# w_ada units of a decoder block at other places in the weight stream

### Which function is being tuned?

```python
mod = (silu(c) @ w_ada + b_ada)[:, None, :]
shift_m, scale_m, gate_m, shift_f, scale_f, gate_f = jnp.split(mod, 6, axis=-1)
h = rmsnorm(x, g_pre_mix) * (1 + scale_m) + shift_m
z = h @ w_in
(q_lat, kv_lat, k_rope, gq, gk, gv, g_lr, g_og, gate_a, gate_b) = jnp.split(z, IN_OFFSETS, axis=-1)
y_a = mla_branch(...) @ w_branch_a           # softmax attention, 8 heads
y_b = gla_branch(...) @ w_branch_b           # gated linear attention, 4 heads
merged = sigmoid(gate_a) * y_a + sigmoid(gate_b) * y_b
x = x + gate_m * rmsnorm(merged @ w_mix_out, g_post_mix)
h = rmsnorm(x, g_pre_ffn) * (1 + scale_f) + shift_f
f = conv_ffn(h, w_ffn_up, conv_w, conv_b, w_ffn_down)    # w_ffn_up 2048 x 11264
return x + gate_f * rmsnorm(f, g_post_ffn)
```

### What was edited?

- FFN: in each of the first eight groups the four loads of w_ada stand after the units 9, 11, 13 and 15 of the group's 16 instead of 3, 7, 11 and 15, and VectorE adds them after it has made w_lo of units 7, 9, 11 and 13 instead of 7, 9, 15 and 17 (a split at index j makes unit j + 2).
- Schedule of the pairs: two units a pair from k = 43 to 53 (before: one to k = 51) and from k = 64 to 79 (before: one for k = 65 to 77), 32 units after k = 82 to 110 and none later (before: 64 from k = 80 to 129). Block 3 is read before block 2 (`ADA_ORDER`), so its columns are taken at k = 56.
- og_s, the split of the linear-attention output that branch b multiplies, is made beside pairs 94 to 97, which are in branch a, one quarter a pair, instead of after the last pair of branch a.
- Start: three units of w_ada and the constants are loaded ahead of x, `positions` has its own semaphore, and VectorE makes the rotary angles after two units of w_ada instead of before the first.
- Linear attention: the scale 1/16 goes into the exponentials, GpSimd clears `suf`, and the gate's pre-activation and the first level come one pair earlier.

```diff
 MLA = at_pair("gk", 1, 8)
-GLA = MLA + 12
-OUT = MLA + 22
-ROWS = OUT + 14
+GLA = MLA + 11
+OUT = MLA + 21
+ROWS = OUT + 17
 FFN = at_pair("ffn")
...
 BANKS = 4
-GATE_BANKS = ((7, 4), (6, 5))
+GATE_BANKS = (7, 4)
...
         n[k] = 2 if k % 2 == 0 or k == 15 else 1
-    for k in list(range(33, MLA + 9)) + list(range(OUT, ROWS - 1)):
+    for k in range(33, MLA):
         n[k] = 1
-    for k in list(range(ROWS + 1, ROWS + 25)) + list(range(ROWS + 27, ROWS + 51)):
-        n[k] = 2 if k % 3 == 0 else 1
-    assert sum(n[:31]) == 48 and sum(n[31:ROWS]) == 32
-    assert sum(n[ROWS:ROWS + 25]) == 32 and sum(n[ROWS + 25:]) == 32
+    for k in list(range(MLA, GLA)) + list(range(OUT, OUT + 16)):
+        n[k] = 2
+    for k in range(ROWS + 1, ROWS + 30):
+        n[k] = 2 if k in (ROWS + 3, ROWS + 6, ROWS + 9) else 1
+    assert [sum(n[:31]), sum(n[31:GLA]), sum(n[GLA:ROWS]), sum(n[ROWS:])] == [48, 32, 32, 32]
     return n
...
 ADA_BEFORE = [16 + sum(ADA_AT[:k]) for k in range(FFN)]
-MOD_3 = ROWS + 26
-MOD_4 = FFN - 2
+MOD_3 = GLA + 2
+MOD_4 = ROWS + 31
+ADA_ORDER = (0, 1, 3, 2, 4, 5)
...
                     kt, half = a % ADA_BLOCK // 2, a % 2
-                    c0 = a // ADA_BLOCK * D + half * AC
+                    c0 = ADA_ORDER[a // ADA_BLOCK] * D + half * AC
                     sp.dma_start(ada[:, r], w_ada[kt * P:(kt + 1) * P, c0:c0 + AC]).then_inc(ada_loaded[r], 16)
...
                 small(rows[dst0:dst0 + n, 0, :], as_rows(v), first_rows_loaded)
+            sp.dma_start(fixed[:], const_f).then_inc(const_loaded, 16)
+            for a in range(3):
+                load_ada(a)
+            sp.dma_start(pos_i[:], positions[0:1, :].to_broadcast([P, S])).then_inc(pos_loaded, 16)
             sp.dma_start(x_tok[:], x[0].rearrange("(t p) d -> p t d", p=P)).then_inc(x_loaded, 16)
-            sp.dma_start(fixed[:], const_f).then_inc(const_loaded, 16)
-            sp.dma_start(pos_i[:], positions[0:1, :].to_broadcast([P, S])).then_inc(const_loaded, 16)
-            for a in range(12):
+            for a in range(3, 14):
                 load_ada(a)
             load_pair(0)
-            for a in range(12, 16):
+            for a in range(14, 16):
                 load_ada(a)
...
                                   two_kt(w_ffn_up, 256 * j, part * FF + UC * g))
-                        if with_ada and j in (3, 7):
-                            n = 2 * part + j // 4
+                        if with_ada and 8 * part + j in (9, 11, 13, 15):
+                            n = (j - 1) // 2
                             sp.wait_ge(ada_used, a0 + 4 * g + n)
...
                     pe.wait_ge(gate_pre, 8)
+                    pe.wait_ge(ctx_lo, H)
                     pe.wait_ge(tile_empty, START[PAIRS[MLA][0]][0] + 2)
...
                     gla_norm_sum((n - 3) // 2)
+                if k == MOD_3:
+                    pe.wait_ge(gate_pre, 8)
+                    mod_columns(4, 3 * ADA_BLOCK)
                 if k == ROWS:
...
                     pe.wait_ge(post_loaded, 16 * 5)
-                    gate_rows(3 * ADA_BLOCK, brow_m)
-                if k == MOD_3:
+                    gate_rows(4 * ADA_BLOCK, brow_m)
+                if k == MOD_4:
                     pe.wait_ge(gg_ready, 1)
-                    mod_columns(4, 4 * ADA_BLOCK)
-                if k == MOD_4:
                     mod_columns(5, 5 * ADA_BLOCK)
...
                 d0, d1 = halves(dec, h)
-                A(d1, halves(pre, h)[1], ACT.Exp)
-                A(d0, halves(suf, h)[0], ACT.Exp).then_inc(dec_ready, 1)
+                A(d1, halves(pre, h)[1], ACT.Exp, scale=1.0 / TAU)
+                A(d0, halves(suf, h)[0], ACT.Exp, scale=1.0 / TAU).then_inc(dec_ready, 1)
...
                     exps(h)
-                if k == MLA + 11:
+                if k == GLA:
                     gate_exp()
-                if k == MLA + 12:
                     gate_log()
...
                     A(og[:], og[:], ACT.Silu).then_inc(og_silu, 1)
-                if kind == "ba" and g == 3 and last:
+                q = k - at_pair("ba") - 1
+                if 0 <= q < 4:
                     act.wait_ge(og_gated, 4)
                     act.wait_ge(tile_ready, first_tile("ba"))
-                    for q in range(4):
-                        A(og_s[:, 4 * q:4 * q + 4, 0], o_gla[:, 4 * q:4 * q + 4], ACT.Copy).then_inc(og_hi, 1)
+                    A(og_s[:, 4 * q:4 * q + 4, 0], o_gla[:, 4 * q:4 * q + 4], ACT.Copy).then_inc(og_hi, 1)
                 if kind == "bb" and last:
...
-            dve.wait_ge(const_loaded, 2 * 16)
-            chain(V.tensor_copy(pos_f[:], pos_i[:]))
-            chain(V.tensor_scalar(ang[:], pos_f[:], inv_freq[:, 0:1], None, ALU.mult))
...
-            V.tensor_scalar(red[:], red[:], 3.1415925, -3.1415925, ALU.min, ALU.max).then_inc(angle_ready, 1)
+            def angles():
+                dve.wait_ge(const_loaded, 16)
+                dve.wait_ge(pos_loaded, 16)
+                chain(V.tensor_copy(pos_f[:], pos_i[:]))
+                chain(V.tensor_scalar(ang[:], pos_f[:], inv_freq[:, 0:1], None, ALU.mult))
...
+                V.tensor_scalar(red[:], red[:], 3.1415925, -3.1415925, ALU.min, ALU.max).then_inc(angle_ready, 1)
...
                     ft = 4 * n + i
-                    V.tensor_scalar(suf[:, ft], ps[:, GATE_BANKS[n][i // 2], (i % 2) * S:(i % 2 + 1) * S],
+                    V.tensor_scalar(suf[:, ft], ps[:, GATE_BANKS[i // 2], (i % 2) * S:(i % 2 + 1) * S],
                                     vec[:, V_BGLA + ft:V_BGLA + ft + 1], None, ALU.add).then_inc(gate_pre, 1)
...
                 dve.wait_ge(gate_soft, 1)
-                chain(V.scalar_tensor_tensor(pre[:], suf[:], 0.0, dec[:], ALU.min, ALU.subtract))
-                V.tensor_scalar(pre[:], pre[:], 1.0 / TAU, None, ALU.mult)
-                V.memset(suf[:], 0.0).then_inc(decay_ready, 1)
-                dve.wait_ge(decay_ready, 1)
+                V.scalar_tensor_tensor(pre[:], suf[:], 0.0, dec[:], ALU.min, ALU.subtract).then_inc(pre_ready, 1)
+                dve.wait_ge(pre_ready, 1)
...
             for a in range(16):
-                if a == 4:
+                if a == 2:
+                    angles()
+                if a == 8:
                     dve.wait_ge(rms_x, 1)
...
                 if kind == "ba" and last:
-                    if g == 0:
-                        for q in range(4):
-                            dve.wait_ge(og_gated, q + 1)
                     for b in range(2):
...
                         V.tensor_tensor(dst, two_tiles((t0 + b) % BANKS), dst, ALU.mult).then_inc(tile_empty, 1)
-                    if g == 3:
-                        for q in range(4):
-                            dve.wait_ge(og_hi, q + 1)
-                            ks = slice(4 * q, 4 * q + 4)
-                            V.tensor_tensor(og_s[:, ks, 1], o_gla[:, ks], og_s[:, ks, 0].bitcast(F32), ALU.subtract)\
-                                .then_inc(og_lo, 1)
+                q = k - at_pair("ba") - 1
+                if 0 <= q < 4:
+                    dve.wait_ge(og_hi, q + 1)
+                    ks = slice(4 * q, 4 * q + 4)
+                    V.tensor_tensor(og_s[:, ks, 1], o_gla[:, ks], og_s[:, ks, 0].bitcast(F32), ALU.subtract)\
+                        .then_inc(og_lo, 1)
                 if kind == "bb" and last:
...
                         split_at(u0 + 8 * part, j, g, 16)
-                        if with_ada and j in (5, 7):
-                            n = 2 * part + (j - 5) // 2
+                        if with_ada and part == 0 and j in (5, 7, 9):
+                            n = (j - 5) // 2
                             ada_unit(a0 + 4 * g + n, 3, 2 * g + n // 2, n % 2, 16 * (a0 // RING + 4 * g + n + 1))
...
                         split_at(u0 + 8 * part, j, g, 16)
+                    if with_ada and part == 0:
+                        ada_unit(a0 + 4 * g + 3, 3, 2 * g + 1, 1, 16 * (a0 // RING + 4 * g + 4))
                     taps(part, 1)
...
             nc.gpsimd.memset(attn1[:], 0.0).then_inc(attn_zero, 1)
+            pool.wait_ge(pre_ready, 1)
+            nc.gpsimd.memset(suf[:], 0.0).then_inc(decay_ready, 1)
             pool.wait_ge(mod_psum, 6)
```

More of the change, by code:

```diff
@@ L286, in build @@
         first_rows_loaded, masks_loaded = sem("first_rows_loaded"), sem("masks_loaded")
+        pos_loaded = sem("pos_loaded")
         gate_w_loaded, post_loaded, x_again_loaded = sem("gate_w_loaded"), sem("post_loaded"), sem("x_again_loaded")
@@ L305, in build @@
         recip_x, attn_zero, suffix_ready = sem("recip_x"), sem("attn_zero"), sem("suffix_ready")
+        pre_ready = sem("pre_ready")
         h_ready, h_hi, h_lo = sem("h_ready"), sem("h_hi"), sem("h_lo")
@@ L698, in gate_preact @@
                 else:
-                    pe.wait_ge(pt_copied, H)
-                    pe.wait_ge(ctx_lo, H)
+                    pe.wait_ge(gate_pre, 4)
                 for i in range(4):
                     ft = 4 * n + i
```

(27 more changed lines are left out.)

### What does the profiler show before the change?

One profiled execution on the slowest core, in us unless ns is written; L12 is line 12 of the kernel. 1 busy time (PEld: TensorE's weight loads), 2 busy tenths in 40 slices (PEclk: granted clock), 3 DMA queues, 4 the chain that ended last, 5 costly groups with the idle time before them and its releaser, 6 DMA issues.

```text
span 1829.5 us, 29229 instructions
## 1 busy us (share of the span) xinstructions
PE 1658.2 (91%) x11650; PEld 1548.2 (85%) x11650; DVE 1131.3 (62%) x1285; ACT 819.7 (45%) x1053; POOL 3.7 (0%) x9
## 2 busy tenths in 40 slices
PE   1999999998999999899969797878878999999997
PEld 1899998788999799898858797878778899788886
DVE  5677867657845587768755564555556566444444
ACT  4457775555444443334434333343434454333432
POOL 0000000000000000000000000000000000000000
PEclk8899999998999899899979898989898999999999
DMA  8899977642367598679843445454544656455553
GB/s 290 274 326 337 322 236 228 219 153 93 109 207 246 178 318 312 228 247 344 324 160 116 173 171 197 165 210 148 197 171 173 191 187 195 163 193 192 194 187 138
DMA packets 196857, 389.31 MB, mean 213 GB/s; under 512 B 18445, under 2 KB 31503, under 8 KB 196007
## 3 DMA queue, kind: packets, MB, share of 16 engines
q1 hardware_dynamic: 196775, 388.17, 62.3%
HBM read 386.02 MB, written 2.10 MB: 212 GB/s over the span
## 4 chain that ended last, share of the span: by engine, by line
PE 71%; DVE 9%; DMA 7%; issue 5%; ACT 5%; SPq 1%; DVEq 0%; ACTq 0%
PE ps L544 14%; PE ps L546 14%; PE ps L548 14%; PE ps L573 7%; PE ps L571 7%; PE ps L572 7%; DMA raw<-in_w_ffn_up 6%; ACT w_hi L890 3%; DVE w_lo L1232 3%; PE ps L730 2%; DVE acc L1266 2%; DVE acc L1255 1%; DMA ada<-in_w_ada 1%; DVE conv_v L1626 1%; DVE hid_f L1639 1%
## 5 line engine op out<-in xcount | busy, mean ns | idle before, releaser
L1232 DVE TENSOR_TENSOR w_lo<-raw,w_hi 128x1024 fp32r<-128x1024 f32 x530 | 627.1, 1222 | 615.6 <-ACT w_hi L890 614.0
L890 ACT ACTIVATE w_hi<-raw 128x1024 fp32r<-128x1024 f32 x530 | 536.1, 1052 | 843.5 <-PE ps L548 449.0
L544 PE MATMUL ps<-h2t,w_hi 128*128 128x256 f32 x1408 | 409.9, 291 | 42.4 <-DVE w_lo L1232 42.4
L546 PE MATMUL ps<-h2t,w_hi 128*128 128x256 f32 x1408 | 406.1, 288 | 0.0
L548 PE MATMUL ps<-h2t,w_lo 128*128 128x256 f32 x1408 | 405.4, 288 | 0.0
L544 PE MATMUL ps<-ht,w_hi 128*128 128x256 f32 x1152 | 327.7, 284 | 5.8 <-DVE ht L1314 4.0
L546 PE MATMUL ps<-ht,w_hi 128*128 128x256 f32 x1152 | 323.9, 281 | 0.0
L548 PE MATMUL ps<-ht,w_lo 128*128 128x256 f32 x1152 | 323.8, 281 | 0.0
L544 PEld LDWEIGHTS ps<-h2t,w_hi 128*128 128x128 f32 x1408 | 281.1, 200 | 44.2 <-issue 43.4
L546 PEld LDWEIGHTS ps<-h2t,w_hi 128*128 128x128 f32 x1408 | 281.4, 200 | 0.0
L548 PEld LDWEIGHTS ps<-h2t,w_lo 128*128 128x128 f32 x1408 | 280.3, 199 | 0.0
(11 more groups left out here) (260 smaller groups left out, 1997.1 us busy)
## 6 DMA issues: line engine op xcount, KB each, us to landing
ada<-in_w_ada SPq DMA_DIRECT2D x192, 512.0 KB, 6.7
raw<-in_w_ffn_up SPq DMA_DIRECT2D x176, 512.0 KB, 5.8
raw<-in_w_in SPq DMA_DIRECT2D x168, 512.0 KB, 5.0
raw<-in_w_ffn_down SPq DMA_DIRECT2D x88, 512.0 KB, 4.3
raw<-in_w_branch_b SPq DMA_DIRECT2D x32, 512.0 KB, 5.9
raw<-in_w_mix_out SPq DMA_DIRECT2D x32, 512.0 KB, 6.0
raw<-in_w_branch_a SPq DMA_DIRECT2D x16, 512.0 KB, 5.7
raw<-in_w_q_up SPq DMA_DIRECT2D x12, 256.0 KB, 4.1
```

The lines of the kernel that those rows point to most:

```text
L544: mm(o, w_hi[:, s, k, cols], moving[:, kt, 0], start=opens, stop=False, skip_group_check=True)
L546: mm(o, w_hi[:, s, k, cols], moving[:, kt, 1], start=False, stop=False, skip_group_check=True)
L890: A(w_hi[:, slot], raw[:, slot], ACT.Copy).then_inc(hi_done, 1)
L1232: V.tensor_tensor(w_lo[:, slot], raw[:, slot], w_hi[:, slot].bitcast(F32), ALU.subtract)\
```

### How fast was the old version?

| | us |
|---|---|
| median of 3 runs | 1820.86 (1819.65 to 1825.15) |
| the profiled execution's own time | 1831.27 |
| its span in the profile | 1829.5 |
| TensorE busy | 1658.2 (91%) |
| VectorE busy | 1131.3 (62%) |
| ScalarE busy | 819.7 (45%) |
| bytes read from HBM | 386.02 MB, 212 GB/s over the span |

### What happened to the run time?

Faster: a run takes 5.8% less time than it did.

| | before | after |
|---|---|---|
| median, us | 1823.01 (1819.65 to 1836.09, 4 runs) | 1721.21 (1716.92 to 1722.92, 4 runs) |
| ratio after / before | | 0.9425 (95% interval 0.9375 to 0.9476) |
| span of the profiled execution, us | 1829.5 | 1715.1 |
| TensorE busy | 91% | 94% |

The change saves 102 us, more than forecast; the time lies just under the lower end of the range, 1722 us.

A forecast was written before the change was run, and what follows sets the result against it. The prediction put the gain in the FFN, where TensorE waits for w_lo because SyncE's waits drain the weight buffers. Its terms, 72 + 7 + 5 - 8 = 76 us saved, gave 1745 us, range 1722 to 1785.

The forecast's parts named there:

- The mechanism: In the FFN, SyncE's waits after units 7 and 15 empty all four raw buffers, twice in each of eight groups.
- the FFN term: Eight FFN groups with w_ada go from 58 us to 48: 80 us if all do, 72 counted for some late units.
- w_ada would be there in time: In the FFN, w_ada issued about two units ahead lands in 3.7 us, within a pair's 6 us.
- the way to a slower kernel that the prediction named: In the FFN, four w_ada waits a group hold back w_lo: 80 us more, about 1,900 us; chance of slower 0.04.
- og_s, the split that branch b multiplies, made earlier: Ahead of branch b, making og_s earlier removes most of TensorE's 7.2 us wait; counted as 7 us.
- The start and the gate chain: At the kernel's start and in the gate chain, the earlier start and shorter chain save 5 us.
- The loss to more loads in attention and after it: 13 more units in attention and some 19 in the 506 to 600 us stretch cost 8 us for both.

### Why the direction was right and the time fell below the range

**The main cause.** The kernel gains because SyncE no longer waits, inside the FFN's weight stream, for an add of w_ada that VectorE makes only after using the last loaded weights. Those waits drained the ring of weights twice in each of eight groups. Without them the eight groups took 374.9 us instead of 467.7, 92.8 of the change's gain. Moving only the FFN's loads and adds took 0.9463 of the time before (1732.4 us), and all the rest of the change 0.9913. Giving the FFN's w_ada a second buffer, with nothing moved, took 0.9381 (1713.8 us). That run settles the wait as the cause.

**The mechanism: right.** The prediction read from the code that SyncE's waits drain all four weight buffers twice a group. The trace before shows it: a weight load that starts only after the add and takes 6.81 us, and a TensorE idle for 6 us. After the change the add that SyncE waits for follows a weight unit at least four back, by the code; the prediction said some two, which changes nothing in its argument.

**The size of the FFN term: too small; this is the step that failed.** The prediction took 58 us for a group with w_ada and 48 for one without, called 80 us the most that could be saved and counted 72. But 48 us was the width of a window that had been cut by hand inside an all-busy stretch; a stretch without idle time shows as all busy at any width. The matmul counts of the two windows give it away: the 48 us held 425 matmuls, while a group has 385 (3081 / 8). The 58 us came out right by luck, as that window held 383. Timed from first matmul to first matmul, a group with w_ada takes 58.5 us (467.7 / 8) and the second of the groups without it 43.7 (from 1478.4 to 1522.1 us). With two buffers a group with w_ada takes 44.2 us. So up to 114.0 us could be saved, and not 80. The change saved 92.8 us of it, and 95.7 with the next two groups, where 72 had been counted.

**What the 114.0 us are made of.** Only 75.6 of the 114.0 us are idle time, which the list of waits shows. The other 38.4 us are busy time, matmuls at a granted clock of 0.50 after the stalls: 11 of them in 2 us where 20 run at 1.00. The prediction named the clock of 0.91 but gave it no price of its own.

**That w_ada would be there in time: wrong, though small.** It was expected to land in 3.7 us, before VectorE asks for it. After the change the issues of the eight groups show:

```profile
raw<-in_w_ffn_up SPq DMA_DIRECT2D x126, 512.0 KB, 4.7
ada<-in_w_ada SPq DMA_DIRECT2D x32, 512.0 KB, 4.6
```

And VectorE's waits in them (us in total, times, longest):

```profile
DVE w_lo L1238 <- ACT w_hi L897: 64.4, 32, 4.8
DVE acc L1272 <- DMA ada<-in_w_ada: 40.0, 23, 3.4
```

VectorE stands 40 us for w_ada, 23 times, and the w_lo behind it comes late: the 17.85 us that TensorE still idles, nearly all of it in waits for w_lo (17.8 us, 14 times). Behind one of them the chain runs from a w_ada load of 4.67 us over VectorE's add and the work after it to w_hi, w_lo and TensorE; for the others this is not shown. This is the milder form of the way to a slower kernel that the prediction named, in which four stalls a group of the old size in place of two would give 1,900 us. These waits, at most 2.3 us on TensorE, left the granted clock of the groups at 1.00. With two buffers VectorE never waits for w_ada in these groups.

**og_s, the split that branch b multiplies, made earlier: right in kind, short in size.** The prediction took the 7.2 us wait ahead of branch b for the whole price. Moved alone, og_s saved 7.3 us around that wait, nearly all idle time, and 2.7 us of slow matmuls behind it.

**The start and the gate chain: 5 us counted, about 2 measured.** The first matmuls on w_ada's sums come at 43.02 us instead of 45.07. The last sums of the linear-attention norm come 2.05 us earlier as well (576.91 us instead of 578.96), so on balance nothing was gained in between; a gain of the gate chain and a loss of the same size there would look the same.

**The loss to more loads in attention and after it: 8 us counted, none found on balance.** Both kernels take 461.09 us from those first matmuls into the levels of the linear attention (45.07 to 506.16 and 43.02 to 504.11). From there to the last of those sums, where the change loads two units a pair, both take 72.80 us (to 578.96 and to 576.91), with TensorE all busy, while the DMA share of the stretch rose from 0.62 to 0.83. There the extra loads fit.

In sum, 95.7 + 10 + 2 = 107.7 us of the 114.4 between the profiled spans, against 72 + 7 + 5 - 8 = 76 forecast. Nearly all of the other 6.7 us lies between the norm's sums and the FFN, and no term stood for it: TensorE waits 2.9 us less there for w_lo, and the rest is busy time, not tested alone. By the medians the change saves 102 us; the profiled run of the kernel before took 8 us more than its median, the one after 4 us less. The ratio's interval of 0.9375 to 0.9476 is 96 to 114 us.

### What carries over to other kernels?

A load in a shared in-order queue that waits for its buffer's last use holds up every load behind it: let it wait for a use that lies well back, with a second buffer, before moving loads about. Price a stall of TensorE by two terms, its idle time and the matmuls at half clock after it, which the profile counts as busy. For the time of one step of a loop, measure from its first instruction to the next step's, never by the width of a busy window.

### What did the runs show of the hardware?

The idle time of the FFN's stalls, 75.6 us, came with 38.4 us of slower matmuls, half as much again. The waits that the change left, 17.85 us in the eight groups and none above 2.3 us, came with 3.8 us (357.05 - 353.25) and a mean granted clock of 1.00.

Half clock came without idle time too. In branch b of the kernel before, from 778 to 786 us, TensorE was all busy and had been since 746 us, yet its mean granted clock there was 0.57. What stands out in the trace is 32 matmuls of one column each, from 776.1 us to 780.1. In each of the four experiments the clock fell at the same 32 as well, to 0.50 to 0.55 in the slowest 2 or 4 us. In the changed kernel, at 809.4 to 812.8 us, they left it at 1.00, so the cause stays open. A busy TensorE is therefore to be read beside its granted clock.
